# One layer with 64 routed experts: other tiles in the two extra weight places, routing per stream, and the last step's products regrouped

## The diff under test

Four things change. (1) The two extra places held both gate tiles of the first step; now `early_tile0` holds the up tile of expert 0 and `xn` the gate tile of expert 4, so that the ring holds both first gate tiles, and their places are refilled after the gate product. (2) The router's logits of each stream have their own bank, and their sigmoid and group maxima are made per stream; stream 1's first residual stands ahead of stream 0's layer input on VectorE. (3) The spread of `g2` over the tokens, three parts and one before, is done in one, two and one, and its copies and banks change places. (4) In the last two steps the combine products of the first step are split around the transposes of the activations, both down products run in a row, and both halves of the last combine come behind them, with their scaling behind the last lower part.

```diff
-            return (i - EARLY) % NTILE
-
-        def weights_of(kind, par, part, j, opening):
+        EARLY_AT = ((0, 2), (1, 0))
+
+        def slot_of(i, unit=None):
+            return i - (i > 2) if unit == 0 else (i - EARLY) % NTILE
+
+        def weights_of(kind, par, part, j, unit=None):
 
             i = tile_of(kind, par, part, j)
-            return early_tile[i][:, 0:EW] if opening and i < EARLY else tile(slot_of(i))
-
-        def weights_ready(pe, kind, par, part, j, n_load, opening):
+            return early_tile[unit][:, 0:EW] if (unit, i) in EARLY_AT else tile(slot_of(i, unit))
+
+        def weights_ready(pe, kind, par, part, j, n_load, unit=None):
 
             i, load = tile_of(kind, par, part, j), load_of(kind, par, n_load)
-            if opening and i < EARLY:
-                pe.wait_ge(early_loaded[i], 16)
+            if (unit, i) in EARLY_AT:
+                pe.wait_ge(early_loaded[unit], 16)
             else:
-                pe.wait_ge(tile_loaded[slot_of(i)], load * 16 + (16 if i >= EARLY else 0))
+                pe.wait_ge(tile_loaded[slot_of(i, unit)], load * 16 + (16 if unit == 0 or i >= EARLY else 0))
 
         block = ctx.enter_context(nc.Block())
 
@@ -499,17 +502,20 @@
                 load_chunk(i)
...
-            def load_tile(i, part, e):
-                sp.dma_start(tile(slot_of(i)), (gate_dram, up_dram, down_dram)[part][e]).then_inc(tile_loaded[slot_of(i)], 16)
-
-            def load_early(i):
-                sp.dma_start(early_tile[i][:, 0:EW], gate_dram[i]).then_inc(early_loaded[i], 16)
+            def load_tile(i, part, e, unit=None):
+                slot = slot_of(i, unit)
+                sp.dma_start(tile(slot), (gate_dram, up_dram, down_dram)[part][e]).then_inc(tile_loaded[slot], 16)
+
+            def load_early(unit, part, e):
+                sp.dma_start(early_tile[unit][:, 0:EW], (gate_dram, up_dram, down_dram)[part][e]).then_inc(early_loaded[unit], 16)
+
+            def load_first(i):
+                load_tile(i, i % 6 // 2, 2 * (i // 6) + i % 2, 0)
 
...
             sp.wait_ge(wout_half_used, 1)
-            for part in (0, 2):
-                for j in range(2):
-                    load_tile(tile_of(PAIR, 1, part, j), part, 2 + j)
+            for i in (5, 6, 9, 10):
+                load_first(i)
             sp.wait_ge(hm_ready, 2)
             sp.wait_ge(state_out, 16 * 6)
-            load_early(0)
+            load_early(0, 1, 0)
             product(sp, "y1_1")
-            for j in range(2):
-                load_tile(tile_of(PAIR, 1, 1, j), 1, 2 + j)
+            for i in (7, 8, 11):
+                load_first(i)
             product(sp, "x2T3")
-            load_early(1)
-            for j in range(2):
-                load_tile(tile_of(PAIR, 0, 0, j), 0, 4 + j)
+            load_early(1, 0, 4)
+            load_tile(1, 0, 5)
             sp.wait_ge(x1_ready, 4)
...
-            refill(PAIR, 0, PAIR, 4, fixed=True)
+            for i, step, done in ((2, 0, 0), (3, 0, 0), (4, 0, 1), (5, 0, 2), (6, 0, 2), (7, 1, 0), (8, 1, 0), (9, 1, 1),
+                                  (10, 1, 1), (11, 1, 2)):
+                released(PAIR, step, done)
+                load_tile(i, i % 6 // 2, 4 + 2 * (i // 6) + i % 2)
             sp.wait_ge(order_ready, 1)
...
-            rt = claim("rt")
 
             def route_logits(s):
 
+                rt = claim(f"rt{s}")
                 for k in (0, 4, 1, 5, 2, 6, 3, 7):
                     pe.wait_ge(hT_low if k < 4 else hT_high, 4 * s + k % 4 + 1)
-                    ins = mm(rt[:, s * NE:(s + 1) * NE], hT[:, k, s * P:s * P + P], rw[:, k, :],
+                    ins = mm(rt[:, 0:NE], hT[:, k, s * P:s * P + P], rw[:, k, :],
                              start=(k == 0), stop=(k == 7))
                 return ins
 
@@ -1056,13 +1063,14 @@
                         ins = nc.tensor.transpose(ps[:, k * P:k * P + P], hT[:, 4 * a + k, s * P:s * P + P], ident[:, :])
                     complete(f"hb{s}_{a}", ins)
 
-            route_logits(0)
+            complete("rt0", route_logits(0))
             turn_back(0)
+            pe.wait_ge(g2_biased, 1)
+            mod_spread("g2", (0,))
             turn_tokens(1)
-            complete("rt", route_logits(1))
+            complete("rt1", route_logits(1))
             turn_back(1)
-            pe.wait_ge(g2_biased, 1)
-            mod_spread("g2", (0, 1, 2))
+            mod_spread("g2", (1, 2))
 
             def shared_product(ps, off):
                 w = ws[:, off:off + EW].rearrange("p (k f) -> p k f", k=KD)
@@ -1110,13 +1118,12 @@
 
                 for a in range(2):
                     evacuated(pe, f"hb0_{a}")
-                for name in ("gg2_1", "gg2_0"):
-                    evacuated(pe, name)
-                pe.wait_ge(one_ready, 1)
+                pe.wait_ge(first_stream, 1)
...
                 for a in range(2):
                     evacuated(pe, f"hb0_{a}")
-                for name in ("gg2_1", "gg2_0"):
-                    evacuated(pe, name)
-                pe.wait_ge(one_ready, 1)
+                pe.wait_ge(first_stream, 1)
                 pe.wait_ge(posm_ready, 1)
                 for k in range(2):
                     for i, (s, h) in enumerate(((0, hhi), (0, hlo), (1, hhi), (1, hlo))):
                         if (k, i) == (0, 2):
+                            pe.wait_ge(one_ready, 1)
                             pe.wait_ge(drained[where["hb1_1"]], drains["hb1_1"] - 1)
                         if (k, i) == (0, 3):
                             for a in range(2):
@@ -1148,20 +1155,21 @@
...
-                    ins.then_inc(c_used, 1)
-
-            def down(kind, par, n, n_load, group, last, ends=False):
+                    elif i == 1:
+                        ins.then_inc(c_used, 1)
+
+            def down(kind, par, n, n_load, group, last, ends=False, unit=None):
                 w = P // kind
                 for i, h in enumerate((1, 0)):
                     if ends and i == 0:
                         pe.wait_ge(last_columns, 16 * NSLOT)
-                    elif ends:
-                        combine(par, n, final=True, halves=(0,))
                     if i == (1 if ends else 0):
                         for j in range(kind):
-                            weights_ready(pe, kind, par, 2, j, n_load, False)
+                            weights_ready(pe, kind, par, 2, j, n_load, unit)
...
-                combine(0, n, starts)
+                combine(0, n, starts, halves=(0,) if ends else (0, 1))
                 if shared == "gate":
                     pe.wait_ge(sg_copied, 1)
                 elif shared == "rest":
@@ -1263,6 +1267,8 @@
                 if not last:
                     gather(0, group + 1)
                 activations_turned(n + 1)
+                if ends:
+                    combine(0, n, halves=(1,))
                 if not last:
                     for q in range(1, 4):
                         gather(q, group + 1)
@@ -1271,25 +1277,27 @@
...
+            def scores_out(s):
+                ps = product(act, f"rt{s}")
+                drain(f"rt{s}", A(sc[:, s, :], ps[:, 0:NE], ACT.Sigmoid))
+
+            scores_out(0)
             upper_tokens(0, 0)
             layer_input(1)
+            copy_out("gg2_0", gb[:, 0, 0:512])
             upper_tokens(0, 1)
-            ps = product(act, "rt")
-            A(sc[:, :, :].rearrange("p s e -> p (s e)"), ps[:, 0:2 * NE], ACT.Sigmoid).then_inc(score_ready, 1)
-            act.wait_ge(score_ready, 1)
-            act.sem_inc(drained[where["rt"]], 1)
+            scores_out(1)
+            for s in range(NST):
+                evacuated(act, f"rt{s}")
+            act.sem_inc(score_ready, 1)
             for a in range(2):
                 upper_tokens(1, a)
-            for i in range(4):
+            A(table_load[:, :], rstd[:, 1, 0:1], ACT.Silu)
+            for i in range(1, 4):
                 copy_out(f"gg2_{i}", gb[:, i // 2, 512 * (i % 2):512 * (i % 2) + 512])
-            A(table_load[:, :], rstd[:, 1, 0:1], ACT.Silu)
 
             def gathered(group):
 
@@ -1994,8 +2008,8 @@
             mixed_rest("hm1", 1)
             residual(0, 1)
...
             residual(0, 1)
             second_norm(0)
+            residual(1, 0)
             layer_input(0)
-            residual(1, 0)
             residual(1, 1)
             second_norm(1)
             layer_input(1)
...
-            for a in range(2):
-                lower_tokens(0, a)
-            dve.wait_ge(score_ready, 1)
             dve.wait_ge(late_consts, 3)
-            chain(V.tensor_tensor(bi[:, :, :], sc[:, :, :], bc(rb[:, :], 1, [P, NST, NE]), ALU.add))
             for s in range(NST):
+                evacuated(dve, f"rt{s}")
+                chain(V.tensor_tensor(bi[:, s, :], sc[:, s, :], rb[:, :], ALU.add))
                 for g in range(NG):
                     ins = V.max(b8[:, s, g, :], bi[:, s, g * GE:(g + 1) * GE])
+                if s == 0:
```

(103 more changed lines are left out.)

## What the kernel has to compute

```python
def moe_ffn(h, router_w, router_bias, w_gate, w_up, w_down, ws_gate, ws_up, ws_down):
    ...
    scores = jax.nn.sigmoid((t @ router_w).astype(jnp.float32))
    biased = scores + router_bias.astype(jnp.float32)
    grp = biased.reshape(n_tok, N_GROUPS, N_EXPERTS // N_GROUPS)
    grp_score = jnp.sum(lax.top_k(grp, 2)[0], axis=-1)
    _, grp_idx = lax.top_k(grp_score, TOPK_GROUPS)
    ...
    _, top_idx = lax.top_k(jnp.where(exp_mask, biased, -jnp.inf), TOP_K)
    ...
    def expert_block(args):
        tb, gb = args
        a = jax.nn.silu(jnp.einsum('td,edf->tef', tb, w_gate)) * jnp.einsum('td,edf->tef', tb, w_up)
        return jnp.einsum('tef,efd->td', a * gb[..., None], w_down)
    ...
    shared = (jax.nn.silu(t @ ws_gate) * (t @ ws_up)) @ ws_down
    return (routed.reshape(n_tok, d) + shared).reshape(b, L, d)

    # in trunk_layer
    x = x + g1 * y
    hn = rms_norm(x, norm2_w) * (1 + sc2) + sh2
    x = x + g2 * moe_ffn(hn, ...)
```

## Baseline

| what | value |
|---|---|
| time, median of 3 runs (lowest, highest) | 663.37 us (661.47, 664.08) |
| the profiled execution's own time, and its span | 660.78 us, 659.0 us |
| mean granted TensorE clock | 0.962 |
| TensorE, VectorE, ScalarE busy | 584.3, 212.1, 167.1 us |
| read from HBM over the span | 250.06 MB, 382 GB/s |
| opening's gate and up products (in the chain of waits) | 183.92 us, for 7.08 us |

### One profiled run, no edit

The page is one execution under the profiler, slowest core; times in us unless marked ns, Lnnn a source line. Parts: engine busy times, 40 slices in busy tenths (PEclk is TensorE's granted clock), DMA queues, the critical chain, the costliest instruction groups (busy, mean ns, idle before and its releaser), DMA issues.

```text
span 659.0 us, 11019 instructions
## 1 busy us (share of the span) xinstructions
PE 584.3 (89%) x4524; PEld 407.9 (62%) x4524; DVE 212.1 (32%) x472; ACT 167.1 (25%) x298; POOL 29.3 (4%) x75
## 2 busy tenths in 40 slices
PE   0789999999799999799999999587999999998573
PEld 0478777778666676465676757355567676674241
DVE  0296768687722212012122122020121212121104
ACT  3163627663622121021212212010212121211100
POOL 1340210010100000000000000000000000000000
PEclk9979999999999999899999999788999999998788
DMA  8998599979959999999999999999999999999992
GB/s 324 382 336 311 201 363 385 408 299 399 421 200 381 373 409 420 420 422 420 422 420 420 420 422 419 422 421 420 420 421 420 420 420 421 421 421 422 420 373 88
DMA packets 49286, 252.55 MB, mean 383 GB/s; under 512 B 5816, under 2 KB 9024, under 8 KB 24912
## 3 DMA queue, kind: packets, MB, share of 16 engines
q1 hardware_dynamic: 47008, 246.50, 92.5%
q0 software_dynamic: 1840, 4.21, 2.0%
q10 hardware_dynamic: 384, 1.08, 0.4%
HBM read 250.06 MB, written 1.72 MB: 382 GB/s over the span
## 4 chain that ended last, share of the span: by engine, by line
PE 69%; DMA 22%; DVE 3%; ACT 3%; issue 1%; SPq 1%; ACTq 0%; DVEq 0%
PE bank L1166 24%; DMA ring<-in_w_up 19%; PE bank L1204 11%; PE bank L1138 6%; PE bank L1178 6%; PE bank L766 3%; PE bank L825 3%; PE bank L821 3%; PE bank L829 3%; DMA xt<-in_x_sample 1%; DMA ring<-in_w_in 1%; PE bank L928 1%; PE bank L1017 1%; PE bank L1103 1%; PE bank L1019 1%
## 5 line engine op out<-in xcount | busy, mean ns | idle before, releaser
L1166 PE MATMUL bank<-ring,xe 128*64 128x256 f32 (+1 forms) x2016 | 193.0, 404 | 29.2 <-DMA ring<-in_w_up 23.7
L1166 PEld LDWEIGHTS bank<-ring,xe 128*64 128x64 f32 (+1 forms) x2016 | 129.2, 133 | 98.8 <-issue 55.1
L1204 PE MATMUL bank<-ring,actT 128*64 128x512 f32 (+1 forms) x512 | 98.5, 626 | 7.5 <-DMA ring<-in_w_down 4.2
L2111 DVE TENSOR_TENSOR act_e<-bank,sil 128x256 f32<-128x256 f32 x26 | 11.0, 425 | 197.4 <-ACT sil L1561 197.4
L1569 ACT ACTIVATE yhi<-bank,gslot 128x512 fp32r<-128x512 f32 x52 | 35.8, 689 | 124.5 <-PE bank L1204 124.5
L2122 DVE SCALAR_TENSOR_TENSOR ylo<-bank,gslot,yhi 128x512 fp32r<-128x512 f32 x52 | 39.0, 751 | 86.5 <-ACT yhi L1569 86.4
L1561 ACT ACTIVATE sil<-bank 128x256 f32<-128x256 f32 x26 | 10.0, 386 | 211.4 <-PE bank L1166 211.4
L1204 PEld LDWEIGHTS bank<-ring,actT 128*64 128x64 f32 (+1 forms) x512 | 29.9, 130 | 54.0 <-issue 52.9
L1138 PE MATMUL bank<-pone,hhi 128*128 128x256 f32 x204 | 51.8, 291 | 0.0
L1138 PE MATMUL bank<-pone,hlo 128*128 128x256 f32 x204 | 50.6, 285 | 0.0
L1178 PE MATMUL bank<-yhi,ptone 128*128 128x512 f32 x104 | 43.9, 422 | 3.4 <-DVE ylo L2122 3.4
(11 more groups left out here) (335 smaller groups left out, 612.5 us busy)
## 6 DMA issues: line engine op xcount, KB each, us to landing
ring<-in_w_up SPq DMA_DIRECT2D x64, 1024.0 KB, 19.9
ring<-in_w_gate SPq DMA_DIRECT2D x62, 1024.0 KB, 18.3
ring<-in_w_down SPq DMA_DIRECT2D x60, 1024.0 KB, 18.2
ring<-in_w_mod SPq DMA_DIRECT2D x12, 2048.0 KB, 13.2
ring<-in_w_in SPq DMA_DIRECT2D x5, 2048.0 KB, 15.2
ring<-in_w_out SPq DMA_DIRECT2D x2, 2048.0 KB, 17.7
ring<-in_w_down SPq DMA_DIRECT2D x8, 512.0 KB, 13.9
ring<-in_w_in SPq DMA_DIRECT2D x1, 1024.0 KB, 7.0
```

What stands on the lines that cost most here:

```text
L1166: ins = mm(bank[6][j * w:(j + 1) * w, part * FE:(part + 1) * FE], xe[:, k, slots], weights[:, k, :], start=(k == 0), stop=(k == KD - 1))
L1204: ins = mm(bank[4 + h][j * w:(j + 1) * w, :], actT[:, f, j * w:(j + 1) * w], weights[:, f, 512 * h:512 * h + 512], start=(f == 0), stop=(f ...
```

## Measured

The kernel needs nearly the same time, 0.39% less.

| | before | after |
|---|---|---|
| median | 662.27 us (661.33 to 664.08, 14 runs) | 659.72 us (657.63 to 661.44, 14 runs) |
| ratio, 95% interval | | 0.9961 [0.9949, 0.9973] |
| profiled execution, its span | 660.78 us, 659.0 us | 658.89 us, 657.1 us |

The kernel is 2.55 us faster, 1.8 to 3.4 us by the interval.

A forecast was written before the change was run, and what follows sets the result against it. Transfers were taken to bound the kernel once the experts' weights stream, at 420 GB/s from 250 us on. The terms 0 + 0.8 + 2.0 gave 2.8 us less, 660.5 us, range 657.9 to 662.9 us.

The forecast's parts named there:

- The extra places: Opening: two tiles refilled earlier fill some 2 us of the hole at 178 to 191 us, but later only wait longer: 0.
- the last hole: Transfers at 246 to 250 us, 354 GB/s, said to end with TensorE's release at 248.59 us, making earlier loads wait.
- The routing: Opening, up to `chosen` and the first gather: TensorE starts the experts, and so the steady stream, some 0.8 us earlier.
- what was given back: Routing: two lower parts stand ahead of `posm`, and the first gather waits for the last of them; no separate size.
- The end: Behind the last up product: down products in a row, last multiplications at about 650.3 instead of 652.28 us: 2.0 us.
- The strongest way to the other side: Opening: ScalarE's queue delays `chosen` by 2 us and a lower clock costs 2 more: about 665 us; slower had 0.06.
- Its second term, the clock: Opening: a lower granted clock, 0.87 having been granted at 178 to 191 us, costs 2 us more.

## Afterwards

### Why the prediction was right, and which of its terms were mis-sized

The main cause of the gain of 2.55 us is two shorter chains that do not touch the weight stream itself: routing decided earlier, which brought the larger part, and a shorter end. With the routing's edits alone the kernel was 1.8 us faster (ratio 0.9973 [0.9957, 0.9989]). Routing and regrouped end together, with the extra places as before, were 2.7 us faster (0.9959 [0.9941, 0.9977]), the whole change 2.55 us (0.9961 [0.9949, 0.9973]). The forecast was 2.8 us less, 660.5 us, counted from the 663.37 us of three runs; over 14 runs the kernel before took 662.27 us and the changed kernel 659.72 us. Point by point:

- **The extra places, forecast 0: right.** With the other tiles alone the kernel took 663.03 us, ratio 1.0002 [0.9987, 1.0017]. The transfers were 25 GB/s faster over 178 to 218 us and 83 GB/s slower over 245 to 250 us: what was loaded ahead was waited off at the last hole, where the ring was full and TensorE had to free a place. Counted from the load that SyncE issues behind the token mixer's last output product, the common load of all traces, as much had moved after 100 us as before (36.73 against 36.79 MB). One detail was wrong: the forecast had that hole end with the release at 248.59 us. It lies at about 246 us and ends with the down tiles released behind the product that ends at 244.8 us; the gate load at 248.59 us only extends the stream. Both releases are TensorE's, so the 0 stands.
- **The routing, forecast 0.8 us: too small.** With it alone the kernel was 1.8 us faster, 0.7 to 2.8 us by the interval, which just takes in the 0.8. `chosen` was done 1.60 us earlier, counted from the common load, in all three kernels with it. The forecast named gains of some 2.3 us (1 us for the residual, 0.6 us of maxima, a lower part of 0.69 us) and kept 0.8, so what was given back was put, without a sum, at some 1.5 us. Both sides were mis-sized. The residual ended 1.03 us earlier, as forecast, but the maxima and the lower part brought only 0.6 us more at `chosen`, as VectorE then waited 0.28 us for stream 1's score. What was given back between `chosen` and the first gather, by the two lower parts and the gather's wait, was 0.35 us (the gather starts at 13.66 instead of 14.91 us from the same load, 1.25 us earlier). The first expert product started 1.75 us earlier; the 0.5 us more fit the clock, as part of the stretch at half the clock lay ahead of the gather (from the gather's start to the first expert product it took 5.49 instead of 5.99 us, and 4.56 us in the trace where no such stretch fell on it).
- **The end, forecast 2.0 us: right in the changed kernel's trace, too large for the end alone.** From the end of the last up product to VectorE's last end the old order takes 14.9 us and the new one 12.57 us in the changed kernel, 2.33 us less. Alone it brought 0.8 us (ratio 0.9988 [0.9972, 1.0004]); 2.0 lies just outside. What the forecast had not counted is the landing of the last weights: the second down product now comes early enough to wait for them (0.6 us in the trace of the end alone, 0.9 us with the routing), and the stage is then 13.2 to 13.5 us. That is 1.4 to 1.7 us less than before, so the wait explains a part of the shortfall, and the rest lies within the noise. With the last 2 MB left out there is no such wait, and the new order was worth 2.1 us against the old (give or take 1.3 us; in the traces 12.42 against 14.89 us). In the changed kernel's own trace the last up product was slow (6.34 us, granted clock 0.53) and the weights had landed when the second down product began. An up product as fast as the old one would probably have met the wait there too; no trace of the changed kernel shows that.
- **The strongest way to the other side did not happen.** Stream 1's score, forecast as possibly delayed by ScalarE's queue, left ScalarE 0.7 us earlier than before (7.40 against 8.11 us from the same load). Its second term, the clock, is real: with routing and end alone a stretch at half the clock fell on the whole gather, and the first expert product started 1.4 us later than in the two other traces with the same routing. In that trace the gate load of the first QUAD step left only 0.3 us earlier than before; that the kernel is 2.7 us faster rests on its times.

So the sum came out right in part by luck: one term was too small by 1.0 us and another too large by 1.2 us. Measured singly they are 0, 1.8 and 0.8 us, and 2.7 us together. Which of the three edits in the routing brought its gain was not tried by itself; the traces give 1.03 us of the 1.60 us at `chosen` to the residual's earlier place.

A lower clock behind a wait shows at the end too. In all eight traces TensorE idled 3.7 to 5.0 us for the last up tile, and the up product then took 5.1 to 6.3 us, where the same product at 604.92 us in the trace with the routing alone, behind 1.6 us of idling, took 3.69 us. The length of the wait does not settle it: behind 3.7 us of idling the up product took 5.35 us at 453.92 us in the kernel before (granted clock 0.68), and 3.66 us at 453.80 us in the changed kernel (1.00). The Trainium skill, in "TensorE: Matmul & The Clock Gate", section "HAM oscillation — how this bites in real kernels", describes how waits for transfers bring the clock down again and again. The traces agree at the last up tile, with 0.53 granted over 635 to 640 us in the changed kernel, and not at every such wait.

### What to carry to other kernels

In a stream that is full from some point on, find the last hole and ask which engine's release ended it: loading more ahead of that hole only makes it longer, while bringing that engine forward moves everything behind it. At the end of such a stream, a chain that is shortened can run into the landing of the last data; take that landing as a lower bound for each step before its gain is counted. Compare single traces by intervals from a common event, as two executions of the kernel before lay up to 4.2 us apart here; and let many runs decide on gains of 1 to 2 us, as even such an interval differed by 1.4 us between two traces of the same routing.

### What the runs showed of the hardware

- Leaving out the last 2 MB of a 250 MB stream saved nothing (ratio 0.9998 [0.9984, 1.0012]), where some 5 us of transfer at 420 GB/s had been expected to bring 3 to 5 us: the transfers that the chain waited for had been issued earlier, and landed no sooner.
- In the trace with the other tiles alone, the waited-for up tiles landed 2.7 to 2.9 us late while the total rate stayed at 421 GB/s, and 25 GB/s went on for 3 us at the end. It looks like one of 16 engines running behind, which no run tested. By the Trainium skill, "DMA: Bandwidth & Descriptors", section "Why a DMA increments its semaphore by 16 and not by 1", a transfer counts as landed only when all the engines that carry it are done, which fits. No run here shows what would bring an engine behind.
- At the opening each trace has a stretch at half the clock, 3.4 us long in six traces and 6.8 us in two, that began at another place of the same code: over the router's logits in one trace, shortly ahead of the gather or in it in the others. With the old routing it cost the same wherever it lay: in five traces, the one with the long stretch among them, the first expert product started 20.78 to 20.96 us behind the common load. With the new routing it started at 19.15 and 19.17 us, and at 20.59 us where the long stretch covered the gather. What was not settled: how often the long one occurs, and so how much of the routing's 1.8 us is the clock's.
- Behind equal waits of 3.7 us for a tile, the same product ran at full clock in three traces (3.66 us at about 454 us, the changed kernel among them) and partly at half the clock in the kernel before (5.35 us). What decides between the two was not tried.
